# Differential attention: the score products of the two components alternate per block of 512 keys

## The chip, the cores and the metric

One core of one Trainium2 chip runs the whole step. The metric is the device time in microseconds (us), the lower the better; comparisons are made between runs of both kernels on the same chip.

## The reference

Two layers of a streaming encoder run over 1024 prompt rows and 64 sample rows (a second stream, with 256 cached keys). The first layer holds the mixer that is touched here, differential attention with 4 heads: each head has two components of 64 query and key columns, and one set of 128 value columns.

```python
def diff_core(q, k, v, lam, mask):
    s = jnp.einsum('bqhmd,bkhmd->bhmqk', q, k).astype(jnp.float32) * (A_DH ** -0.5)
    if mask is not None:
        s = jnp.where(mask, s, -jnp.inf)
    p = jax.nn.softmax(s, axis=-1)
    a = p[:, :, 0] - lam * p[:, :, 1]
    return jnp.einsum('bhqk,bkhe->bqhe', a.astype(v.dtype), v)
```

In the prompt the mask lets a row see all chunks of 64 keys up to its own; the sample rows see their 256 cached and 64 new keys. Around it stand projections, a pooling mixer, windowed attention in the second layer, and a gated FFN after each; they are not changed.

## The kernel before

The program is written out by hand for each engine, which runs its own list in order; semaphores tie them together (`S("name")`). The stage works on 36 pairs p of a row tile t and a head h, in the order of `PAIRS`: tiles 7, 6, 5, 4 (1024, 896, 768, 640 keys), tile 8 (the 64 sample rows, 320 keys), then tiles 3, 2, 1, 0 (512 to 128 keys), four heads each.

The steps of a pair:

- **TensorE, `scores(p)`**: queries (128 rows) times keys for each component m. Component 0 lies on partitions 0 to 63 of the operands, component 1 on partitions 64 to 127, so the two use different halves of the array's rows. The products are f32, and each shows in the profile as two passes, each a weight load and a matmul (L1857). Blocks hold up to 512 keys, one PSUM bank each. In the last block of a prompt tile a small bf16 product adds the mask (L1859). The pair's component m raises `at_s0` or `at_s1` when its last product is done.
- **VectorE**: `maxes` takes the negated row maximum of a component (L1303), `combine` takes reciprocals of both sums and one step for the factor, then forms E0 + c E1 (L1315 to L1322). Its order for step p is maximum 0 of p, combination of p-1, maximum 1 of p.
- **ScalarE**: `exps` takes both exponentials with their row sums (L840; the sum is read by an instruction of its own, and `at_exp0` or `at_exp1` rises then), then copies of transposed weights of p-1 (L857), then the output of p-3 (L868, L872).
- **TensorE again**: `values(p-2)` (L1888), then `probs(p-1)`, the transposes of the combined weights, which wait for the combination (L1873).

So TensorE's order is scores of p, values of p-2, transposes of p-1. Four PSUM banks belong to the scores. A pair with more than 512 keys takes two banks for each component, all four; it can only begin when the exponentials of the pair before have read them. With up to 512 keys a component takes one bank, two pairs fit, and the wait is for the exponential of two pairs before. `before` in `scores` is that count; each component waited for its own exponential alone:

```python
before = p if p and (two_banks(p) or two_banks(p - 1)) else p - 1
if before > 0:
    pe.wait_ge(S(f"at_exp{m}"), before)
```

After the stage come the output projection and the FFN, whose products take most of the kernel's time.

Of the kernel before, what the change touches and what calls it, by code (L numbers as in the profile page):

```python
# [57 lines left out]
def build(nc, io):  # L58
    ctx = ExitStack()
    with ctx:  # L60
# [11 lines left out]
        def at(name, off, shape, dt=F32):  # L72
            return nc.alloc_sbuf_tensor_at(name, shape, dt, offset=off)
# [22 lines left out]
        qT = at("qT", R1, [P, A_H, R])  # L96
        kT = at("kT", R1 + 17408, [P, A_H, R])
# [9 lines left out]
        kAll = at("kAll", RK, [P, A_H, PAST + DEC])  # L107
# [48 lines left out]
        def small(name, shape, dt=F32):  # L156
            nonlocal o
            size = int(np.prod(shape[1:])) * (2 if dt == BF16 else 4)
            t = at(name, o, shape, dt)
            o += (size + 31) // 32 * 32  # L160
            return t
# [13 lines left out]
        maskL = small("maskL", [P, P], BF16)  # L175
        maskR = small("maskR", [P, 2, 256], BF16)
# [27 lines left out]
        PS = ctx.enter_context(nc.psum_tensor("PS", [P, 8, 512], F32))  # L204
# [8 lines left out]
        def rows_of(t):  # L213
            return slice(P * t, P * t + ROWS[t])
# [4 lines left out]
        def products(s, k, nk, wh, wl, xh, xl):  # L219

            for n, (w, x) in enumerate(((wh, xh), (wh, xl), (wl, xh))):
                for c, (a, width) in enumerate(CHUNKS):
                    last = nc.tensor.matmul(PS[:, 3 * s + c, 0:width], w, x[:, a:a + width],  # L223
                                            start=(k == 0 and n == 0), stop=(k == nk - 1 and n == 2))
            return last
# [3 lines left out]
        def S(name):  # L229

            if name not in made:
                made[name] = ctx.enter_context(nc.semaphore(name))
            return made[name]
# [101 lines left out]
        def two_banks(p):  # L335

            return KEYS[PAIRS[p][0]] > 512
# [1385 lines left out]
        def _(pe):  # L1723
# [107 lines left out]
            for st in range(2):  # L1831
                for g in range(4):
                    last = nc.tensor.transpose(PS[0:HIST, 6 + st, g * P:(g + 1) * P], ue[:, g, st, :], ident[:, :])
# [4 lines left out]
            for b in range(2):  # L1838
                for h in range(A_H):
                    last = nc.tensor.transpose(PS[:, 4 + b, h * P:(h + 1) * P], kcn[:, b, h * P:(h + 1) * P], ident[:, :])  # L1840
# [3 lines left out]
            def scores(p):  # L1844
                t, h = PAIRS[p]
                nq, L = ROWS[t], KEYS[t]
                for m in range(2):
                    before = p if p and (two_banks(p) or two_banks(p - 1)) else p - 1
                    if before > 0:
                        pe.wait_ge(S(f"at_exp{m}"), before)  # L1850
                    half = slice(64 * m, 64 * m + 64)
                    for a in range(0, L, 512):
                        w = min(512, L - a)
                        masked = t < 8 and a + w == L
                        out = PS[0:nq, 2 * m + (a // 512 if two_banks(p) else p % 2), 0:w]
                        keys = kT[half, h, a:a + w] if t < 8 else kAll[half, h, a:a + w]
                        last = nc.tensor.matmul(out, qT[half, h, rows_of(t)], keys, start=True, stop=not masked)  # L1857
                        if masked:
                            last = nc.tensor.matmul(out[:, w - 64:w], maskL[half, :], maskR[half, 0, 192:256],  # L1859
                                                    start=False, stop=True)  # L1860
                    last.then_inc(S(f"at_s{m}"), 1)

            def probs(p):
                t, h = PAIRS[p]
# [28 lines left out]
            for p in range(NP_ + 2):  # L1893
                if p < NP_:
                    scores(p)
                if p >= 2:
                    if p == 2:
                        pe.wait_ge(S("ue_ev"), 1)
                        pe.wait_ge(S("vc_in"), 16)
                    values(p - 2)  # L1900
                if 1 <= p <= NP_:
                    if p == 1:
                        pe.wait_ge(S("kc_ev"), 3)
                    probs(p - 1)
            for t in range(RT):
# [7 lines left out]
                for h in range(A_H):  # L1913
                    last = nc.tensor.transpose(PS[:, 4 + t % 2, h * P:h * P + nr], oN[0:nr, t, h, :], ident[0:nr, 0:nr])  # L1914
# [4 lines left out]
                if t < 4:  # L1919
                    k = OUTP[0]["ks"][t]  # L1920
                    last = products(0, t, KT, whi_op[0][:, 0, k, :], wlo_op[0][:, 0, k, :], xn0[0][:, k, :], xn0[1][:, k, :])
# [219 lines left out]
            for j, (a, n) in enumerate(((0, 4), (4, 4), (8, 1))):  # L2141
                if j == 2:
                    pe.wait_ge(S("oi_vn"), 1)
                for i in range(n):
                    t = a + i
                    last = nc.tensor.transpose(PS[0:ROWS[t], 6 + j % 2, i * P:(i + 1) * P], vz_o[:, rows_of(t)], ident[:, :])
# [144 lines left out]
```

## Time and profile before

| | before |
|---|---|
| time, median of 3 runs | 2531.14 us (2526.54 to 2532.52) |
| span of the profiled execution | 2530.6 us (the page gives no other time for it) |
| PE busy | 2454.9 us, 97% |
| PEld busy | 2373.9 us, 94% |
| DVE busy | 1393.0 us, 55% |
| ACT busy | 810.7 us, 32% |

In a timeline neighbouring instructions of one engine with the same line and tiles are merged into one row, with their count; a row's length then runs from the first start to the last end.

### The profile page before, as it was taken

How to read it: one execution, taken by the hardware profiler on the slowest of the kernel's cores; microseconds unless marked ns; L12 is line 12 of the kernel's file. 1: busy time of each engine (PE TensorE's matmuls, PEld its weight loads, DVE VectorE, ACT ScalarE, POOL GpSimd, SP SyncE). 2: the span in 40 equal slices, each digit the busy share in tenths (PEclk: the TensorE clock that was granted, in tenths of full speed). 3: DMA queues.
4: the chain of work that ended last, by engine and by line, in shares of the span. 5: the costliest groups of instructions: out<-in, count | busy, mean ns of one | idle time of the engine just before them, and what ended most of it. 6: DMA issues, size and time to landing. Idle time of an engine off the chain costs nothing.

```text
span 2530.6 us, 36238 instructions
## 1 busy us (share of the span) xinstructions
PE 2454.9 (97%) x14953; PEld 2373.9 (94%) x14953; DVE 1393.0 (55%) x1961; ACT 810.7 (32%) x1394; POOL 161.3 (6%) x107
## 2 busy tenths in 40 slices
PE   8998987999999999999999989999999999999998
PEld 7997656999999999999999978899999999999998
DVE  4436564455555555555574577445555565555557
ACT  4324574222222222222145466323222222212224
POOL 3434001000000000000040000000000000000003
PEclk9999898999999999999999989899999999999999
DMA  5112000112110101111002100112111111011101
GB/s 150 51 51 71 10 9 26 42 51 84 33 50 33 50 33 50 50 50 37 30 2 79 28 1 2 34 34 84 51 50 34 49 33 50 33 50 50 50 1 73
DMA packets 107743, 110.43 MB, mean 44 GB/s; under 512 B 3032, under 2 KB 97663, under 8 KB 107660
## 3 DMA queue, kind: packets, MB, share of 16 engines
q1 hardware_dynamic: 102724, 106.81, 13.3%
q10 hardware_dynamic: 4936, 2.47, 0.4%
q8 instruction: 57, 0.93, 0.2%
q14 instruction: 26, 0.21, 0.0%
HBM read 99.92 MB, written 9.42 MB: 43 GB/s over the span
## 4 chain that ended last, share of the span: by engine, by line
PE 81%; DVE 1%; ACT 1%; issue 0%; ACTq 0%; DVEq 0%
PE PS L223 73%; PE PS L2212 2%; PE PS L2167 1%; PE PS L2195 1%; PE PS L2015 1%; PE PS L2066 1%; PE PS L2225 0%; PE PS L2027 0%; PE PS L259 0%; PE PS L285 0%; ACT zs_o L703 0%; PE PS L1914 0%; DVE resid L1707 0%; DVE resid L1690 0%; ACT E L1116 0%
## 5 line engine op out<-in xcount | busy, mean ns | idle before, releaser
L223 PE MATMUL PS<-xhi,uphi_f 128*128 128x364 f32 x2064 | 456.9, 330 | 0.0
L223 PE MATMUL PS<-xhi,uplo_f 128*128 128x364 f32 x2064 | 455.8, 329 | 0.0
L223 PE MATMUL PS<-xlo,uphi_f 128*128 128x364 f32 x2064 | 455.7, 329 | 0.0
L223 PEld LDWEIGHTS PS<-xhi,uphi_f 128*128 128x128 f32 x2064 | 358.3, 188 | 0.9
L223 PEld LDWEIGHTS PS<-xhi,uplo_f 128*128 128x128 f32 x2064 | 358.6, 188 | 0.0
L223 PEld LDWEIGHTS PS<-xlo,uphi_f 128*128 128x128 f32 x2064 | 358.3, 188 | 0.0
L1494 DVE TENSOR_TENSOR resid<-PS,resid 128x728 f32<-128x728 f32 x320 | 216.8, 719 | 181.6 <-PE PS L223 181.6
L223 PE MATMUL PS<-hhi_f,dhi_f 128*128 128x364 f32 (+1 forms) x1008 | 222.9, 330 | 2.2 <-DVE hlo_f L1190 2.2
L223 PE MATMUL PS<-hlo_f,dhi_f 128*128 128x364 f32 (+1 forms) x1008 | 223.0, 330 | 0.0
L223 PE MATMUL PS<-hhi_f,dlo_f 128*128 128x364 f32 (+1 forms) x1008 | 222.8, 329 | 0.0
L223 PE MATMUL PS<-xhi,whi 128*128 128x364 f32 (+1 forms) x888 | 198.7, 332 | 0.4 <-DVE wlo L1190 0.4
L223 PE MATMUL PS<-xhi,wlo 128*128 128x364 f32 (+1 forms) x888 | 196.4, 330 | 0.0
L223 PE MATMUL PS<-xlo,whi 128*128 128x364 f32 (+1 forms) x888 | 196.1, 329 | 0.0
L958 ACT COPY edge<-ext_f 128x4 f32 (+1 forms) x86 | 17.1, 198 | 532.3 <-DVE ext_f L1420 532.3
L223 PEld LDWEIGHTS PS<-hhi_f,dhi_f 128*128 128x128 f32 x1008 | 175.1, 188 | 2.7 <-DVE hlo_f L1190 2.5
L1428 DVE SCALAR_TENSOR_TENSOR c_f<-ext_f,par,c_f 128x1090 f32<-128x1090 f32 x86 | 116.3, 1352 | 110.7 <-ACT c_f L703 110.7
L223 PEld LDWEIGHTS PS<-hhi_f,dlo_f 128*128 128x128 f32 x1008 | 175.4, 188 | 0.0
L223 PEld LDWEIGHTS PS<-hlo_f,dhi_f 128*128 128x128 f32 x1008 | 175.3, 188 | 0.0
L223 PEld LDWEIGHTS PS<-xhi,whi 128*128 128x128 f32 x888 | 153.7, 188 | 2.4 <-DVE wlo L1190 1.0
L223 PEld LDWEIGHTS PS<-xhi,wlo 128*128 128x128 f32 x888 | 154.5, 188 | 0.0
L223 PEld LDWEIGHTS PS<-xlo,whi 128*128 128x128 f32 x888 | 154.4, 188 | 0.0
L1415 DVE COPY ext_f<-par 128x2 f32 (+1 forms) x86 | 14.5, 169 | 242.2 <-PE PS L223 242.1
(279 smaller groups left out, 3142.6 us busy)
## 6 DMA issues: line engine op xcount, KB each, us to landing
graw<-in_w_up SPq DMA_DIRECT2D x22, 1024.0 KB, 5.1
vraw<-in_w_up SPq DMA_DIRECT2D x22, 1024.0 KB, 5.1
draw<-in_w_down SPq DMA_DIRECT2D x22, 1024.0 KB, 5.0
wraw<-in_w_in_even SPq DMA_DIRECT2D x16, 512.0 KB, 3.9
wraw<-in_w_in_odd SPq DMA_DIRECT2D x10, 512.0 KB, 4.3
wraw<-in_w_out_even SPq DMA_DIRECT2D x8, 512.0 KB, 4.1
wraw<-in_w_out_odd SPq DMA_DIRECT2D x8, 512.0 KB, 4.0
out_y_prompt<-yN SPq DMA_DIRECT2D x8, 512.0 KB, 3.8
```

Of the source, the lines that this page charges most:

```text
L223: last = nc.tensor.matmul(PS[:, 3 * s + c, 0:width], w, x[:, a:a + width], start=(k == 0 and n == 0), stop=(k == nk - 1 and n == 2))
L958: nc.scalar.copy(edge[:, :, :, bass.ds(col, 1)], b.ext[:, s, 960:EXT].rearrange("p (a c) -> p a c", c=66)[:, :, 64:66].unsqueeze(3))
L1415: nc.vector.tensor_copy(e[:, 2 + SEQ:4 + SEQ].unsqueeze(2), par[:, 3 * l + 2, :].rearrange("p (i t) -> p i t", i=2)[:, :, bass.ds(T + FT * ...
L1428: nc.vector.scalar_tensor_tensor(out=c, in0=e[:, 1:EXT - 1], scalar=par[:, 3 * l, bass.ds(col + 44, 1)], in1=c, op0=ALU.mult, op1=ALU.add) ...
L1494: last = tt(dst, src, dst, ALU.add)
L2015: last = nc.tensor.matmul(PS[:, y_bank(c, k), 0:w], wt[:, n, col], h[:, n, a:a + w], start=(n == 0 and m == 0), stop=(n == 1 and m == 2))
L2066: last = nc.tensor.matmul(PS[:, 3 + c, 0:width], w[:, 1, k, :], y, start=(k == 0 and n == 0), stop=(k == KT - 1 and n == 2))
L2167: last = nc.tensor.matmul(PS[0:nq, 2 * v + par_, jj * 256 + c0:jj * 256 + c1], q2T[half, 2 * b + jj, rows_of(t)], keys, start=jj == 0, sto ...
L2195: last = nc.tensor.transpose(PS[0:bs, 4 + kt, i * P:i * P + nq], E2[0:nq, v, i, kt * P:kt * P + bs], ident[0:nq, 0:nq])
L2212: last = nc.tensor.matmul(PS[0:nq, 6, i * C_DH:(i + 1) * C_DH], PT2[0:bs, v, kt, i, 0:nq], vals, start=kt == kts[0], stop=kt == 1)
```

## The change

In `scores(p)` the loop over components was the outer one and the loop over blocks of 512 keys the inner one. Now both waits stand ahead of everything, the loop over blocks is the outer one, and within a block first component 0's product, then component 1's is issued; the two mask products follow behind the last block's products. Both semaphores are attached to the last product of their component, as before. Banks, operands, shapes and the number of instructions stay the same.

```diff
--- before.py
+++ after.py
@@ -1844,21 +1844,25 @@
             def scores(p):
                 t, h = PAIRS[p]
                 nq, L = ROWS[t], KEYS[t]
+                before = p if p and (two_banks(p) or two_banks(p - 1)) else p - 1
+                if before > 0:
+                    for m in range(2):
+                        pe.wait_ge(S(f"at_exp{m}"), before)
+                halves = [slice(64 * m, 64 * m + 64) for m in range(2)]
+                for a in range(0, L, 512):
+                    w = min(512, L - a)
+                    masked = t < 8 and a + w == L
+                    outs = [PS[0:nq, 2 * m + (a // 512 if two_banks(p) else p % 2), 0:w] for m in range(2)]
+                    last = [None, None]
+                    for m, half in enumerate(halves):
+                        keys = kT[half, h, a:a + w] if t < 8 else kAll[half, h, a:a + w]
+                        last[m] = nc.tensor.matmul(outs[m], qT[half, h, rows_of(t)], keys, start=True, stop=not masked)
+                    if masked:
+                        for m, half in enumerate(halves):
+                            last[m] = nc.tensor.matmul(outs[m][:, w - 64:w], maskL[half, :], maskR[half, 0, 192:256],
+                                                       start=False, stop=True)
                 for m in range(2):
-                    before = p if p and (two_banks(p) or two_banks(p - 1)) else p - 1
-                    if before > 0:
-                        pe.wait_ge(S(f"at_exp{m}"), before)
-                    half = slice(64 * m, 64 * m + 64)
-                    for a in range(0, L, 512):
-                        w = min(512, L - a)
-                        masked = t < 8 and a + w == L
-                        out = PS[0:nq, 2 * m + (a // 512 if two_banks(p) else p % 2), 0:w]
-                        keys = kT[half, h, a:a + w] if t < 8 else kAll[half, h, a:a + w]
-                        last = nc.tensor.matmul(out, qT[half, h, rows_of(t)], keys, start=True, stop=not masked)
-                        if masked:
-                            last = nc.tensor.matmul(out[:, w - 64:w], maskL[half, :], maskR[half, 0, 192:256],
-                                                    start=False, stop=True)
-                    last.then_inc(S(f"at_s{m}"), 1)
+                    last[m].then_inc(S(f"at_s{m}"), 1)
 
             def probs(p):
                 t, h = PAIRS[p]
```

## Rows read from the trace of the kernel before

**Rows 1.** Windows of the two parts of the stage; columns are named in the first.
```profile
core 0: us, PE busy (x) PEld busy (x) DVE busy (x) ACT busy (x) POOL busy (x), PEclk, DMA share, GB/s
...
270.00:340.00 70.00, 69.51 (x415) 49.14 (x411) 46.64 (x70) 46.19 (x116) 0.00 (x0) 1.00 0.00 1
352.00:393.00 41.00, 30.26 (x205) 18.99 (x202) 28.07 (x70) 32.35 (x115) 0.00 (x0) 1.00 0.11 34
```

**Rows 2.** Timeline, a pair with 896 keys: start us, us, engine, line, count.
```profile
291.74 1.91 PE L1857 MATMUL PS<-kT,qT 64*128 64x512 f32 x5
...
292.71 0.19 ACT L840 ACTIVATION_READ_ACCUMULATOR E<-PS,nm 128x1 f32 x1
...
293.57 1.09 DVE L1303 TENSOR_REDUCE nm<-PS 128x1 f32<-128x896 f32 x1 [1.80 <-PE PS L1859]
...
294.68 1.83 PE L1888 MATMUL PS<-vN,AT 128*128 128x128 f32 x14
...
295.08 1.15 DVE L1322 SCALAR_TENSOR_TENSOR comb<-E,cc 128x896 f32<-128x896 f32 x1
...
296.15 1.09 DVE L1303 TENSOR_REDUCE nm<-PS 128x1 f32<-128x896 f32 x1
...
296.35 0.93 PE L1873 MATMUL PS<-ident,comb 128*128 128x128 f32 x7
...
297.21 1.91 PE L1857 MATMUL PS<-kT,qT 64*128 64x512 f32 x5
...
298.18 0.19 ACT L840 ACTIVATION_READ_ACCUMULATOR E<-PS,nm 128x1 f32 x1
```

**Rows 3.** Timeline, the last pair with 1024 keys.
```profile
274.30 2.04 PE L1857 MATMUL PS<-kT,qT 64*128 64x512 f32 x5
...
275.40 0.19 ACT L840 ACTIVATION_READ_ACCUMULATOR E<-PS,nm 128x1 f32 x1
...
275.64 0.18 PEld L1857 LDWEIGHTS PS<-kT,qT 64*128 64x128 f32 x1 [0.19 <-ACT E L840]
...
276.35 1.22 DVE L1303 TENSOR_REDUCE nm<-PS 128x1 f32<-128x1024 f32 x1 [2.00 <-PE PS L1859]
...
280.44 1.95 PE L1857 MATMUL PS<-kT,qT 64*128 64x512 f32 x5
...
281.45 0.19 ACT L840 ACTIVATION_READ_ACCUMULATOR E<-PS,nm 128x1 f32 x1
```

**Rows 4.** Timeline, the first three pairs, with 1024 keys.
```profile
252.69 3.55 PE L1857 MATMUL PS<-kT,qT 64*128 64x512 f32 x7
...
255.87 0.26 PE L1859 MATMUL PS<-maskR,maskL 64*128 64x64 bf16 x1
...
258.75 3.17 PE L1857 MATMUL PS<-kT,qT 64*128 64x512 f32 x6 [1.84 <-ACT E L840]
...
259.64 0.19 ACT L840 ACTIVATION_READ_ACCUMULATOR E<-PS,nm 128x1 f32 x1
...
266.43 3.92 PE L1857 MATMUL PS<-kT,qT 64*128 64x512 f32 x7
...
270.29 1.23 DVE L1303 TENSOR_REDUCE nm<-PS 128x1 f32<-128x1024 f32 x1 [4.75 <-PE PS L1859]
```

**Rows 5.** Timeline, a pair with 512 keys, and the other layer's score products.
```profile
362.09 1.13 PE L1857 MATMUL PS<-kT,qT 64*128 64x512 f32 x4
...
1505.64 1.13 PE L2167 MATMUL PS<-kd,q2T 64*128 64x256 f32 x8
```

**Rows 6.** Timeline, a pair with 640 keys and the next one's start.
```profile
327.12 1.49 PE L1857 MATMUL PS<-kT,qT 64*128 64x512 f32 x5
...
331.41 1.65 PE L1857 MATMUL PS<-kT,qT 64*128 64x512 f32 x5
...
332.12 0.19 ACT L840 ACTIVATION_READ_ACCUMULATOR E<-PS,nm 128x1 f32 x1
```

**Rows 7.** Windows around the first fall of the granted clock; columns as in rows 1.
```profile
256.54:259.95 3.41, 1.56 (x6) 0.71 (x5) 2.05 (x2) 2.33 (x4) 0.00 (x0) 1.00 0.51 154
260.00:262.00 2.00, 2.00 (x6) 1.09 (x5) 0.52 (x1) 0.00 (x0) 0.00 (x0) 0.50 0.00 0
```

## The prediction

> **What bounds the kernel now.** I read the page's slices first, to find the stage that the change touches: it is the attention of the first layer, some 150 us of 2531, ahead of a long run in which TensorE hardly ever idles, so a delay in this stage moves the end by as much. Then the stage's windows [rows 1]: while the 16 longest pairs run (keys over two banks, 1024 down to 640) TensorE is busy for 69.51 of 70 us; in the short pairs it is busy for 30.26 of 41 us. "Busy" says nothing of what limits, so I went to the timeline of one pair in the steady part [rows 2], a 128-row tile with 896 keys, and followed who starts whom:
>
> - 291.74 the first component's score products start, right after the transposes of the pair before;
> - 293.57 VectorE takes the first component's maximum (1.09 us), then the reciprocal and the combination of the pair *before* (starts 295.08, ends 296.23), then the second component's maximum, to 297.24;
> - 296.35 the transposes of the pair before, which need that combination, end into the next scores at 297.21. One pair takes 297.21 - 291.74 = 5.47 us;
> - 292.90 (292.71 + 0.19) is the end of the exponential of the second component of the pair before. Only then may this pair's second component overwrite its two banks. The next one ends at 298.37.
>
> So the first component starts 1.16 us before its sibling may. That this wait is real is seen in the pair with 1024 keys: its second component's weight load at 275.64 is released by ScalarE's exponential [rows 3], while its first had been running since 274.30.
>
> **The change, part by part.** It has three parts.
>
> *Issue order.* The array already runs the two halves side by side. In the first pair of all no wait applies, and there the row of seven score passes begins and ends its starts ahead of the first component's mask at 255.87, though the first component has only four passes [rows 4]: three passes of the second had overtaken the mask. In the pairs with one bank the four passes of 512 columns take 1.13 us together, and in the other layer, whose loop alternates already, eight passes of 256 columns take 1.13 us as well [rows 5]; one after the other they would need about twice that. So alternating can only bring the second component forward. What waits for the second component is its maximum, and VectorE comes to that only after the combination: 293.57 against 296.15. Value: nothing, hidden behind 2.6 us of VectorE work; without that cover it would be worth at most the 1.16 us by which the second now lags. The first component's own passes keep their spacing (eight alternating passes show no slowing [rows 5]), so its maximum starts 1.83 us after the scores, as now. The number and size of products, masks and weight loads are unchanged. The masks of both components come last; the first one's now stands behind the other's products. In the alternating loop of the other layer that costs nothing that shows [rows 5]; I take 0, bounds 0 and 0.2 us a pair (one mask).
>
> *The waits move together.* Both waits for the exponentials of the previous pair now stand ahead of the first product. The first component's scores, and everything behind them in TensorE's order (the value products of two pairs before, the transposes of the pair before), wait for the second exponential. TensorE's own work is not late by itself, but the loop is: the next first maximum needs the scores, the combination is queued on VectorE behind that maximum, the second maximum behind the combination, the exponential behind the second maximum, and the next scores behind the exponential. Every link can be read from the rows of before, since the new loop is a path that the old trace already runs once:
>
> - 896 keys: scores at 291.74, second exponential ends at 298.37, plus 0.05 us until TensorE starts (275.59 to 275.64 [rows 3]): 6.68 us, where it is 5.47 now. +1.21 us a pair.
> - 1024 keys: 274.30 to 281.64 plus 0.05 is 7.39 us, now 280.44 - 274.30 = 6.14 [rows 3]. +1.25.
> - 640 keys [rows 6]: 327.12 to 332.31 plus 0.05 is 5.24 us, now 4.29. +0.95.
> - 768 keys: the mean of its neighbours, +1.08.
>
> Does TensorE fit into the new loop? Scores 1.83, values 296.35 - 294.68 = 1.67, transposes 0.86: 4.4 of 6.68 us. The transposes start when the combination is done, 4.5 us after the scores, and end at 5.4, so 1.2 us before the next scores. They are no longer what releases them.
>
> *First pairs and the clock.* The granted clock falls from 1.00 to 0.50, its 1.2 GHz level, after a stretch in which TensorE was busy for 1.56 of 3.41 us, 46%; it is back at 1.00 from 270 on, after the third pair's scores, and holds there in the short pairs with 74% [rows 1, 7]. The second pair starts when the first's exponentials are done: now 258.75, then 259.83 + 0.05 = 259.88, +1.13 [rows 4]. It then meets the low clock (0.50 from 260 on). In a pair that begins at low clock the first maximum comes 270.29 - 266.43 = 3.86 us after the scores, against 276.35 - 274.30 = 2.05 at full clock [rows 3, 4], so a low pair takes 7.39 + 1.81 = 9.20 us. Second pair: 9.20 against 266.43 - 258.75 = 7.68, +1.52. Third: 9.20 against 274.30 - 266.43 = 7.87, +1.33 (at full clock 7.39, so -0.48). Fourth: +1.25.
>
> Sum: the four pairs with 1024 keys 1.13 + 1.52 + 1.33 + 1.25 = 5.2; with 896 keys 4 x 1.21 = 4.8; with 768 keys 4 x 1.08 = 4.3; with 640 keys 4 x 0.95 = 3.8 (the last hands on to a pair of one bank, which after a two-bank pair also waits for both). Together 18.2 us. The 19 pairs of one bank behind it wait for exponentials of two pairs before, long done; their order within the array is the same: 0.
>
> The new loop also opens gaps: from values to transposes 1.0 us and from transposes to scores 1.2 us, so the second half of a pair has TensorE busy for 0.9 of 3.1 us, where it was never idle. That is less than the stretches that were followed by the low clock. Scores at low clock cost 1.81 us more with 1024 keys, 1.58 with 896 (in proportion), 1.13 with 640. Bounds: none of the 12 pairs from 896 keys on, 0; all, 4 x (1.58 + 1.36 + 1.13) = 16.3 us. Mean over a pair TensorE is busy for 66%, nearer to the 74% that held than to the 46% that did not, and at low clock it would be busy almost throughout, as it was before the clock came back by 270. So I take two of the twelve, 3 us: total 21.2 us.
>
> The page gives the profiled execution's span, 2530.6 us, and no other time for it; the runs' median is 2531.1, so the two agree and I add to the median: 2552.
>
> **The rivals.**
>
> *Faster: TensorE is what bounds, and the scores get shorter.* TensorE has no gap in the long pairs, and the scores of both components take 294.68 - 291.74 = 2.94 us where the first alone needs 1.83. If the second exponential came early enough, each pair would give back 1.1 us: 16 x 1.1 = 18, time 2513. It needs that exponential to end before the transposes do, 1.16 us earlier than the trace has it at 896 keys and 1.34 us at 1024 (275.59 + 0.05 against 274.30). VectorE and ScalarE show nothing that would bring it forward.
>
> By the Trainium skill ("TensorE: Matmul & The Clock Gate", Part 3, The mechanism) matmuls keep program order in their starts and ends, so that only a loop that alternates the row groups would have them side by side. That rule speaks for the change; with it the old order would run all of the first component before the second. The trace disagrees, by the three passes ahead of the mask at 255.87.
>
> *No difference.* Halves overlap already, and the merged wait is hidden. It needs 1.2 us of slack in the loop, where VectorE works nearly without a pause from 293.57 to 297.24 [rows 2]. Time 2531.
>
> *The clock stays low through the long pairs.* 18.2 + 16.3 = 34.5 us: 2566.
>
> *The halves do not overlap in the new order.* Then both components come at the end of all eight passes: about 1.5 us more on each of 16 pairs (the first component's passes again, 1.83 less its start and mask), 24 us on top: 2576. The other layer's eight passes in 1.13 us speak against it [rows 5].
>
> **How the numbers follow.** A measurement of this kernel tells about 0.3%, 7.6 us, from no change. Chances: forecast 0.76, low clock throughout 0.08, no overlap 0.03 (all three slower by over 0.3%), faster 0.07, no difference 0.06. Likeliest 2552. Its own range: below, no fall of the clock and the third pair at full clock, 18.2 - 1.8 = 16.4, and some us for where later stretches meet the clock, 2543; above, half of the twelve pairs at low clock and the mask's 0.2 us on each, 2563. To keep what is left out near 2 in 10 the range goes up to the low-clock case: 2543 to 2566.
>
> **What would show it.** Right: in the pair with 896 keys the two components' first passes start within some hundredths of a microsecond of each other, 0.05 us after the second exponential; pair to pair 6.7 us; TensorE has two gaps of about 1 us a pair; VectorE's busy time is unchanged; the maximum of the second component still starts at the combination's end; the last combination is some 20 us later and the rest of the program is only shifted. Wrong: a second exponential that ends before the transposes (pair time near 4.3 us), a first maximum more than 2 us after the scores at full clock, or a granted clock of 0.5 over much of the long pairs.

## The result, and the profile after

The change makes the kernel slower: 2547.3 us median (2546.3 to 2553.9, 4 runs) against 2528.8 us (2526.4 to 2532.5, 4 runs), ratio 1.0082 with a 95% interval of 1.0070 to 1.0095. Forecast were 2552 us, 2543 to 2566, slower. The profiled execution took 2546.3 us, its span is 2544.5 us.

The timeline of the changed kernel, two pairs with 896 keys, which answer to [rows 2]:

```profile
298.81 0.19 ACT L840 ACTIVATION_READ_ACCUMULATOR E<-PS,nm 128x1 f32 x1
...
299.15 1.77 PE L1859 MATMUL PS<-kT,qT 64*128 64x512 f32 x8 [1.24 <-ACT E L840]
...
300.88 1.83 PE L1892 MATMUL PS<-vN,AT 128*128 128x128 f32 x14
300.97 1.09 DVE L1303 TENSOR_REDUCE nm<-PS 128x1 f32<-128x896 f32 x1 [3.10 <-PE PS L1862]
...
302.48 1.15 DVE L1322 SCALAR_TENSOR_TENSOR comb<-E,cc 128x896 f32<-128x896 f32 x1
...
303.54 1.08 DVE L1303 TENSOR_REDUCE nm<-PS 128x1 f32<-128x896 f32 x1
...
303.68 0.98 PE L1877 MATMUL PS<-ident,comb 128*128 128x128 f32 x7 [0.97 <-DVE comb L1322]
304.66 1.01 ACT L840 ACTIVATE E<-PS,nm 128x896 f32<-128x896 f32 x1 [1.41 <-DVE nm L1303]
305.57 0.19 ACT L840 ACTIVATION_READ_ACCUMULATOR E<-PS,nm 128x1 f32 x1
...
305.90 1.45 PE L1859 MATMUL PS<-kT,qT 64*128 64x512 f32 x6 [1.24 <-ACT E L840]
```

From the first score pass to the value products it is now 300.88 - 299.15 = 1.73 us, where it was 2.94 before. But what stands in the brackets has changed: TensorE idles for 0.97 us before the transposes, released by VectorE's combination, and for 1.24 us before the scores, released by ScalarE's exponential. From scores to scores it is 305.90 - 299.15 = 6.75 us instead of 5.47. The first maximum comes 1.82 us after the scores, where it came 1.83 after them.

Where the stage lost its time is seen in the starts of its groups of four pairs. Timeline of the kernel before, first scores of the groups with 768 and 640 keys and of the sample pairs (those of 1024 and 896 keys stand in [rows 3, 4], 252.69 and 280.44):

```profile
302.68 1.91 PE L1857 MATMUL PS<-kT,qT 64*128 64x512 f32 x5
...
322.54 1.78 PE L1857 MATMUL PS<-kT,qT 64*128 64x512 f32 x5
...
339.98 0.75 PE L1857 MATMUL PS<-kAll,qT 64*64 64x320 f32 x2
```

And of the changed kernel, all five:

```profile
251.07 3.44 PE L1859 MATMUL PS<-kT,qT 64*128 64x512 f32 x8
...
284.31 2.97 PE L1859 MATMUL PS<-kT,qT 64*128 64x512 f32 x8 [1.37 <-ACT E L840]
...
312.66 1.56 PE L1859 MATMUL PS<-kT,qT 64*128 64x512 f32 x8 [1.24 <-ACT E L840]
...
339.45 1.35 PE L1859 MATMUL PS<-kT,qT 64*128 64x512 f32 x8 [1.11 <-ACT E L840]
...
361.18 0.76 PE L1859 MATMUL PS<-kAll,qT 64*64 64x320 f32 x4 [0.81 <-ACT E L840]
```

| four pairs with | before, us | after, us | lost | forecast |
|---|---|---|---|---|
| 1024 keys | 27.75 | 33.24 | 5.5 | 5.2 |
| 896 keys | 22.24 | 28.35 | 6.1 | 4.8 |
| 768 keys | 19.86 | 26.79 | 6.9 | 4.3 |
| 640 keys | 17.44 | 21.73 | 4.3 | 3.8 |

That is 22.8 us, against 18.2 forecast for the loop and 3 for the clock. The windows of the changed kernel show the clock's part; columns as in [rows 1]:

```profile
284.30:288.10 3.80, 3.79 (x14) 2.18 (x15) 0.78 (x1) 1.50 (x5) 0.00 (x0) 0.56 0.00 0
318.90:322.30 3.40, 3.40 (x12) 2.02 (x13) 0.50 (x1) 1.32 (x5) 0.00 (x0) 0.50 0.00 0
332.50:336.00 3.50, 3.50 (x15) 2.15 (x14) 0.98 (x2) 1.04 (x5) 0.00 (x0) 0.51 0.00 0
276.80:361.20 84.40, 61.05 (x387) 44.43 (x387) 42.65 (x65) 44.95 (x115) 0.00 (x0) 0.92 0.00 1
```

From the fourth pair on, TensorE is busy for 61.05 of 84.40 us, 72%, and three times its scores meet a granted clock near 0.5, the lower of its two levels: that is why the group at 284.31 begins with eight passes in 2.97 us instead of 1.77. The pairs concerned take 1.2 to 1.4 us more; a shorter fall at 356 us costs 0.3.

The median moved by 18.4 us and the long pairs by 22.8. Three things lie between the two. The short pairs, forecast unchanged, took 64.5 us from the first sample scores to the first transpose of the outputs, against 65.8 before (why is not settled). The stage began 1.6 us earlier in this execution (251.07 against 252.69). And the rest of the program, from that first transpose to the end, is not of one length. Windows of before, then of after:

```profile
405.80:2530.60 2124.80, 2094.07 (x12848) 2066.47 (x12848) 1177.10 (x1654) 608.41 (x934) 57.40 (x39) 0.98 0.13 41
```

```profile
425.70:2544.50 2118.80, 2088.74 (x12848) 2061.61 (x12848) 1176.79 (x1654) 608.44 (x934) 56.87 (x39) 0.99 0.13 41
```

The same 12848 matmuls take 6.0 us less, at a granted clock of 0.99 instead of 0.98. In the profiles of the kernels below this part takes 2119 to 2121 us in seven and 2125 us in three, without relation to their edits. Together 22.8 - 1.3 - 1.6 - 6.0 = 13.9 us, the difference of the two spans (2544.5 and 2530.6). So the difference of two spans is good to some 6 us here, and a median taken over longer and shorter executions to a few; pair times carry the argument. The two lowest times of each kernel, 2526.4 and 2526.5 against 2546.3 and 2546.4, lie 19.9 us apart, which is 22.8 less the 1.3 and the 1.6.

### The profile page after: what moved, and what is told of

It reads as the page before. It is cut to its first block, busy times and chain, and to the rows that moved or that the text cites. A ratio compares the mean times of both kernels' runs of the same rounds, so it can differ in the third digit from the quotient of the medians.

```text
span 2544.5 us, 36273 instructions
## 1 busy us (share of the span) xinstructions
PE 2439.0 (96%) x14953; PEld 2362.8 (93%) x14953; DVE 1393.2 (55%) x1961; ACT 810.7 (32%) x1394; POOL 162.0 (6%) x107
## 4 chain that ended last, share of the span: by engine, by line
PE 81%; DVE 2%; ACT 1%; issue 0%; ACTq 0%; DVEq 0%
PE PS L223 73%; PE PS L2216 2%; PE PS L2171 1%; PE PS L2199 1%; PE PS L2019 1%; PE PS L2070 1%; PE PS L2229 0%; PE PS L2031 0%; ACT E L1116 0%; PE PS L259 0%; PE PS L285 0%; ACT zs_o L703 0%; PE PS L1918 0%; DVE resid L1707 0%; DVE wlo L1190 0%
```

## The experiments

Each ratio is to the kernel before, run beside the experiment. Two theories stood at the start. W: the cost is the merged wait, which puts the second exponential into the loop. O: alternating the products costs by itself.

**Waits merged, old order of products.**

```diff
-                for m in range(2):
-                    before = p if p and (two_banks(p) or two_banks(p - 1)) else p - 1
-                    if before > 0:
-                        pe.wait_ge(S(f"at_exp{m}"), before)
+                before = p if p and (two_banks(p) or two_banks(p - 1)) else p - 1
+                if before > 0:
+                    for m in range(2):
+                        pe.wait_ge(S(f"at_exp{m}"), before)
+                for m in range(2):
                     half = slice(64 * m, 64 * m + 64)
```

> The old order of products, component 0 whole and then component 1, with both waits ahead of the first product. Theory W (the cost is the merged wait, which puts the second exponential into the loop of scores, first maximum, combination, second maximum, exponential): as slow as the change, 2545 to 2550 us, 6.7 to 6.8 us from one pair's scores to the next with 896 keys. Rival O (alternating the products is what costs: the halves disturb each other or the first mask comes late): back near the kernel before, under 2535 us, 5.5 us a pair.

2547.9 us median, ratio 1.0077 (1.0064 to 1.0091). Its timeline:

```profile
298.98 1.95 PE L1858 MATMUL PS<-kT,qT 64*128 64x512 f32 x7 [1.24 <-ACT E L840]
...
300.78 1.09 DVE L1303 TENSOR_REDUCE nm<-PS 128x1 f32<-128x896 f32 x1 [3.08 <-PE PS L1860]
...
305.72 1.74 PE L1858 MATMUL PS<-kT,qT 64*128 64x512 f32 x6 [1.24 <-ACT E L840]
```

305.72 - 298.98 = 6.74 us a pair, and the first maximum 1.80 us after the scores. The merged wait alone costs as much as the whole change; without alternation the products overlap too. W holds as far as this goes.

**Alternating, with the second wait ahead of component 1's first product alone.**

```diff
-                if before > 0:
-                    for m in range(2):
-                        pe.wait_ge(S(f"at_exp{m}"), before)
...
                     for m, half in enumerate(halves):
+                        if a == 0 and before > 0:
+                            pe.wait_ge(S(f"at_exp{m}"), before)
```

> The new order of products, but the wait for the second exponential stands ahead of component 1's first product alone. Theory W: component 0's first block (0.96 us with 896 keys) runs ahead of that wait, its second block is queued behind it; the second exponential ended 1.16 us after the scores' start in the kernel before, so the first maximum comes 0.2 to 0.4 us later than there: 5.7 to 5.9 us a pair, 3 to 6 us over the kernel before, 2532 to 2535 us, about three quarters of the loss gone. Rival O: as slow as the change, 2545 to 2550 us.

2544.5 us, ratio 1.0070 (1.0058 to 1.0082), and 304.25 - 297.60 = 6.65 us a pair. This was a miss: three quarters of the loss should have gone, and almost none went. The timeline:

```profile
297.60 2.34 PE L1858 MATMUL PS<-kT,qT 64*128 64x512 f32 x6
...
298.57 0.19 ACT L840 ACTIVATION_READ_ACCUMULATOR E<-PS,nm 128x1 f32 x1
...
298.81 0.30 PEld L1858 LDWEIGHTS PS<-kT,qT 64*128 64x128 f32 x4 [0.92 <-ACT E L840]
...
299.57 0.19 PE L1861 MATMUL PS<-maskR,maskL 64*128 64x64 bf16 x1
299.77 0.81 PE L1858 MATMUL PS<-kT,qT 64*128 64x384 f32 x2
...
300.63 1.09 DVE L1303 TENSOR_REDUCE nm<-PS 128x1 f32<-128x896 f32 x1 [3.00 <-PE PS L1861]
...
304.25 1.12 PE L1858 MATMUL PS<-kT,qT 64*128 64x512 f32 x2
```

The scores did start at 297.60, ahead of the exponential's end at 298.76, and component 0's mask, the product that carries its signal, ended at 299.76. But VectorE's maximum began at 300.63, 0.05 us after the end of component 1's last block (300.58), which stands ahead of that mask in the list. So alternation has a price of its own once the waits are apart. My guess was that a product gives its signal only when the products ahead of it in the program are done; the next run tests that.

**The same, with component 0's mask ahead of component 1's last block.**

```diff
                         last[m] = nc.tensor.matmul(outs[m], qT[half, h, rows_of(t)], keys, start=True, stop=not masked)
-                    if masked:
-                        for m, half in enumerate(halves):
+                        if masked:
                             last[m] = nc.tensor.matmul(outs[m][:, w - 64:w], maskL[half, :], maskR[half, 0, 192:256],
```

> As waits_split, but component 0's mask product, which carries its signal, is issued ahead of component 1's last block. Theory G (a product's signal is given only when the products ahead of it in the program are done: in waits_split the first mask ended at 299.76 us of the profile and VectorE started at 300.63, when component 1's mask was done at 300.61): now only component 1's first block stands ahead of the signal, the first maximum starts 2.3 to 2.5 us after the scores with 896 keys instead of 3.0, a pair takes 6.0 to 6.1 us instead of 6.65, and the time is 2535 to 2540 us. Rival H (VectorE started late there for another reason than the order of signals): the place of the mask in the list changes nothing, 6.65 us a pair, 2543 to 2546 us.

```profile
291.24 2.34 PE L1858 MATMUL PS<-kT,qT 64*128 64x512 f32 x6
...
293.21 0.19 PE L1860 MATMUL PS<-maskR,maskL 64*128 64x64 bf16 x1
...
293.64 1.09 DVE L1303 TENSOR_REDUCE nm<-PS 128x1 f32<-128x896 f32 x1 [2.37 <-PE PS L1860]
...
294.07 0.19 PE L1860 MATMUL PS<-maskR,maskL 64*128 64x64 bf16 x1
...
297.27 1.91 PE L1858 MATMUL PS<-kT,qT 64*128 64x512 f32 x4
```

The first maximum starts 2.40 us after the scores, a pair takes 297.27 - 291.24 = 6.03 us, as theory G had it, and now VectorE starts while component 1 is still at work. It starts 0.06 us after the end of the six passes at 293.58, which stand ahead of the mask in the list and take in component 1's first block. The time is 2541.4 us (2534.1 to 2541.4, 5 runs), ratio 1.0048 (1.0034 to 1.0062): the median is 1.4 us above the range that I gave, the direction and the pair are right. The trace is of the shortest of the five executions. Its 16 long pairs take 93.6 us against 103.3 in waits_split, and the lowest times of the two kernels differ by the same 9.7 us; that the medians differ by only 3.1 is not explained. 0.6 us a pair hung on the place of one small product. The other 0.6 us over the kernel before (6.03 against 5.47) goes with component 0's second block, which still stands behind the wait; no run takes that apart.

**The change, with idle products in the gaps.** From the fourth pair to the sixteenth, four products of the identity with ones stand ahead of the wait for the combination and four ahead of that for the second exponential; their results are overwritten.

```diff
                     for m in range(2):
+                        if m and 3 <= p < 16:
+                            for _ in range(4):
+                                nc.tensor.matmul(PS[:, 0, 0:P], ident[:, :], ones[:, :], start=True, stop=True)
                         pe.wait_ge(S(f"at_exp{m}"), before)
...
+                if 3 <= p < 16:
+                    F = FIRST_FILL[p]
+                    pe.wait_ge(S("at_tev"), F - 1)
+                    for _ in range(4):
+                        nc.tensor.matmul(PS[:, 4 + F % 2, 0:P], ident[:, :], ones[:, :], start=True, stop=True)
                 pe.wait_ge(S("at_comb"), p + 1)
```

> The change, with idle products (identity times ones, results overwritten) in the two gaps of each pair from the fourth to the sixteenth: four ahead of the transposes and four ahead of the wait for the second exponential, 0.9 us each at full clock. Theory C (part of the loss is scores that meet the low clock after a gap: at 284, 319, 333 and 356 us of the profile after): those falls are gone, all pairs with 896 keys take 6.75 us, those with 768 keys 6.05 us, those with 640 keys 5.3 us; 3 to 5 us faster than the change, 2542 to 2545 us. Rival (the clock has no part, the loop is all of it): no gain or, as the fillers drain ahead of the transposes and the scores, up to 3 us slower than the change, 2547 to 2550 us.

2545.2 us, ratio 1.0071 (1.0058 to 1.0083), 0.2 us above the range of theory C. The window from its fourth pair to the end of the sixteenth:

```profile
278.00:357.50 79.50, 75.50 (x579) 60.97 (x580) 42.66 (x65) 45.02 (x115) 0.00 (x0) 1.00 0.01 1
```

The granted clock is 1.00 throughout, and the 13 pairs take 79.5 us instead of 84.4. A pair with 896 keys takes 6.68 us instead of 6.75, since the scores start sooner behind running products; over 13 pairs that is some 0.9 us. So in the profiled executions about 4 of the 4.9 us were the clock's. In the medians it is 2.1 us, within what the rest of the program varies. Nor has every execution as many falls: the profile of waits_merged has one fall from the fourth pair on, not four, and 81.4 us for the same 13 pairs. Its loop is as long, but it leaves TensorE idle for 0.46 us ahead of the transposes, where the changed kernel has 0.97. The loop, 6.7 us a pair, is untouched.

**The change, with both maxima ahead of the combination** in the long pairs.

```diff
-                    maxes(p, [0])
+                    maxes(p, [0, 1] if two_banks(p) else [0])
                 if p >= 1:
                     combine(p - 1)
-                if p < NP_:
+                if p < NP_ and not two_banks(p):
                     maxes(p, [1])
```

> The change, with VectorE taking both maxima of a long pair ahead of the combination of the pair before. Theory W: the second exponential then ends about 5.3 us after the scores' start with 896 keys (1.83 + two maxima 2.2 + an exponential that waits for the first, 1.2, and 0.14 to the start), but the combination comes 1.1 us later, and the transposes behind it end 6.6 us after the scores' start and hold the next scores instead. So 6.6 against 6.75 us a pair, 1 to 3 us faster than the change, 2544 to 2547 us. Rival (the order on VectorE has no part in the loop): 2547 us or more, with no other releaser of the scores than ScalarE.

2547.0 us, ratio 1.0076 (1.0063 to 1.0088), 6.46 us a pair, at the upper end of the range:

```profile
296.19 1.15 DVE L1322 SCALAR_TENSOR_TENSOR comb<-E,cc 128x896 f32<-128x896 f32 x1
296.76 0.20 ACT L840 ACTIVATION_READ_ACCUMULATOR E<-PS,nm 128x1 f32 x1
...
297.39 0.98 PE L1877 MATMUL PS<-ident,comb 128*128 128x128 f32 x7 [1.76 <-DVE comb L1322]
...
298.31 1.13 PE L1859 MATMUL PS<-kT,qT 64*128 64x512 f32 x4
```

The second exponential is ready at 296.96, but the scores start at 298.31, right behind the transposes, which waited for the combination. One loop had only been exchanged for another. In its profile the granted clock stays at 1.00 from 273 us to the end of the long pairs, and the 16 of them take 101.0 us against 110.1. The median does not show that gain; each kernel has only one profile, so this stays open.

**Transposes and values one step later**, in five settings: TensorE does scores of p, values of p-3, transposes of p-2, ScalarE copies p-2 and puts out p-4. The cut below shows TensorE's list, then ScalarE's.

```diff
-                    values(p - 2)
-                if 1 <= p <= NP_:
+                    values(p - 3)
+                if 2 <= p <= NP_ + 1:
...
-                    probs(p - 1)
+                    probs(p - 2)
...
-                if 1 <= p <= NP_:
-                    probs_out(p - 1)
-                if p >= 3:
-                    head_out(p - 3)
+                if 2 <= p <= NP_ + 1:
+                    probs_out(p - 2)
+                if p >= 4:
+                    head_out(p - 4)
```

On the change:

> The change, with the same shift by one step. Theory W (scores, first maximum, combination, second maximum, second exponential, next scores; the transposes have no part in it): 6.7 to 6.8 us a pair with 896 keys, the long pairs gain nothing, 2543 to 2549 us, less only by what the short pairs gain. Rival: a pair takes under 6 us, and the time falls as in later_before.

2550.1 us, ratio 1.0097 (1.0083 to 1.0110). A pair with 896 keys still takes 6.75 us, so the transposes have no part in the new loop. The time is 1.1 us above the range; what the shift costs in the short pairs and at the end I had not counted. From the first sample scores to the first transpose of the outputs this profile has 68.3 us, that of the change 64.5.

On the change, with both maxima first:

> The change, with the shift by one step and with both maxima of a long pair ahead of the combination. Theory W: combination and transposes are both out of the loop, which is then scores, two maxima, the second exponential: 1.83 + 0.05 + 1.09 + 1.1 + 1.2 (it starts when the first is done) + 0.14, 5.3 to 5.4 us with 896 keys, about 6.0 with 1024; 1.3 us less on each of 16 pairs than the change, 2523 to 2530 us. Rival (no such loop; max_first gained only 0.3 us a pair, so neither link matters): 6.4 us a pair or more, 2540 us or more.

```profile
286.50 1.77 PE L1859 MATMUL PS<-kT,qT 64*128 64x512 f32 x8 [0.58 <-ACT E L840]
...
288.32 2.09 DVE L1303 TENSOR_REDUCE nm<-PS 128x1 f32<-128x896 f32 x2 [1.45 <-PE PS L1862]
...
291.39 0.20 ACT L840 ACTIVATION_READ_ACCUMULATOR E<-PS,nm 128x1 f32 x1
...
291.73 1.13 PE L1859 MATMUL PS<-kT,qT 64*128 64x512 f32 x4 [0.58 <-ACT E L840]
```

5.23 us a pair, 2527.2 us, ratio 1.0002 (0.9993 to 1.0011). The time is that of the kernel before again, with the merged wait and the alternation still in place: it was the length of the loop behind the wait that cost. That the two cost nothing any more does not follow; the last run below has the same shift and order of maxima without them.

With the shift kept to the long pairs (ending at the second sample pair) it gains nothing more:

> later_max_first with the shift by one step kept to the long pairs: at the second sample pair TensorE and ScalarE catch up, and from there on the order is that of the kernel before. Theory W: 5.24 us a pair with 896 keys as in later_max_first, and the extra step at the end of the stage (there some 2.5 us more from the last scores to the last value product) is gone: 1 to 3 us under later_max_first, 2524 to 2527 us, just under the kernel before. Rival: the short pairs had gained from the shift too, and nothing is won over 2527 us.

2527.0 us, ratio 0.9998 (0.9989 to 1.0007), on the edge between the two expectations. By the gain, 0.2 us where theory W had 1 to 3, it is the rival that holds.

On the kernel before:

> The kernel before, with transposes and value products of a pair issued one step later on TensorE, and their copies and outputs one step later on ScalarE. Theory W (before, the loop was scores of component 0, first maximum, combination, transposes, next scores; 5.47 us with 896 keys): the combination made in a step is no longer waited for in it, component 0's loop becomes scores, maximum, exponential, 4.2 us, and TensorE's own work of 4.4 to 5 us sets the pair: 4.5 to 5.0 us a pair, 8 to 14 us faster, 2515 to 2521 us, more if the short pairs gain too. Rival T (TensorE's 100% was its bound already): no gain, 5.4 to 5.5 us a pair, 2526 to 2531 us.

2530.5 us, ratio 1.0008 (0.9999 to 1.0017). Theory W was wrong, and Rival T had the time right. The scores of three pairs, with the value products behind two of them, and the window of its long pairs:

```profile
291.62 2.25 PE L1857 MATMUL PS<-kT,qT 64*128 64x512 f32 x5
...
294.91 2.05 PE L1888 MATMUL PS<-vN,AT 128*128 128x128 f32 x16
...
297.66 1.80 PE L1857 MATMUL PS<-kT,qT 64*128 64x512 f32 x6
...
300.06 1.83 PE L1888 MATMUL PS<-vN,AT 128*128 128x128 f32 x14
...
302.59 1.12 PE L1857 MATMUL PS<-kT,qT 64*128 64x512 f32 x2
```

```profile
270.00:340.00 70.00, 69.53 (x402) 49.11 (x401) 43.49 (x66) 44.46 (x111) 0.00 (x0) 0.96 0.00 1
```

TensorE is busy for 69.53 of 70 us (the granted clock is below 1.00 only up to 276 us), but the pairs are not alike. The four with 896 keys take 6.67, 5.12, 6.04 and 4.93 us, at full clock. In the last two the way from the first score pass to the value products is 294.91 - 291.62 = 3.29 us and 300.06 - 297.66 = 2.40 us, in the first two 3.82 and 2.27; values and transposes take 2.5 to 2.9 in each. What differs is how far component 1's products lag behind component 0's, and the second exponential sets that. The one that the third pair waits for ends at 293.13, 1.51 us after its scores start, and 1.51 + 1.78 = 3.29; for the fourth pair it ends at 298.28, and 0.62 + 1.78 = 2.40. In the kernel before it was 1.16 + 1.78 = 2.94. So TensorE counts as busy while one half of its rows works and the other waits, and its "100%" hid a wait for the second exponential. The shift took the combination out of the loop and left that wait in.

With both maxima first as well, still in the old order and with separate waits:

> The kernel before (component 0 whole, then component 1, each behind its own wait) with the shift by one step and both maxima ahead of the combination, so that only the order of products and the waits differ from later_max_first. Theory P (with its own wait, component 1 starts over 1 us behind component 0, the halves run alone for that time, and TensorE is full with 2.9 + 1.7 + 0.9 us): 5.3 to 5.5 us a pair with 896 keys, TensorE busy throughout, 2526 to 2531 us, no faster than later_max_first. Rival (the merged waits still cost there): 4.6 to 5.0 us a pair, under 2522 us.

```profile
285.11 0.20 ACT L840 ACTIVATION_READ_ACCUMULATOR E<-PS,nm 128x1 f32 x1
...
285.32 1.98 PE L1857 MATMUL PS<-kT,qT 64*128 64x512 f32 x7
...
287.59 2.05 PE L1888 MATMUL PS<-vN,AT 128*128 128x128 f32 x16
...
290.34 1.23 PE L1857 MATMUL PS<-kT,qT 64*128 64x512 f32 x3
```

2523.5 us (2519.1 to 2528.0, 12 runs), ratio 0.9983 (0.9974 to 0.9993), the best version of the study, by 0.2%. Neither expectation met it: the four pairs with 896 keys take 5.12, 5.12, 5.01 and 4.79 us. Theory P supposed that component 1 stays over 1 us behind. With both maxima first the two exponentials follow each other at once, and the second has ended (285.31) when the scores start (285.32); the scores of both components take 287.59 - 285.32 = 2.27 us in the old order of products.

Against later_max_first only the waits and the order of products differ. There the scores are shorter, 1.73 us (288.23 - 286.50), but they wait 0.58 us for the exponential. The first sample scores, later_max_first and then this kernel:

```profile
337.40 0.76 PE L1859 MATMUL PS<-kAll,qT 64*64 64x320 f32 x4 [0.88 <-ACT E L840]
```

```profile
328.67 1.09 PE L1857 MATMUL PS<-kAll,qT 64*64 64x320 f32 x4
```

The stages began at 253.07 and 252.31, so the 16 long pairs take 84.3 us with the merged wait and the alternation, and 76.4 without. 5.4 of those 8.0 us lie in the four pairs with 1024 keys, where the granted clock of later_max_first is at 0.50 for longer. The medians differ by 3.7 us (ratios 1.0002 and 0.9983). So even with the shorter loop the change costs something, 0.9 us on the four pairs with 896 keys; how much of it is the merged wait and how much the alternation no run takes apart.

## Why the prediction was right

**The loop.** The steps that I had read as a path through the old trace became the new loop: 6.68 us forecast, 6.75 measured with 896 keys. With the other lengths it is the same, 7.39 forecast and 7.48 measured with 1024 keys, 5.24 and 5.32 with 640. The 0.07 us is in the last link: from the exponential's end (305.76) to the scores it is 0.14 us where TensorE stands idle, not 0.05. Both ways round it was tested: the merged wait alone brings the loss (waits_merged), and shortening what lies in the loop brings the time of the kernel before back with the wait in place (later_max_first).

**Issue order worth nothing.** As the change has it, yes: 6.74 us a pair without alternation, 6.75 with. As a general statement it fell. With separate waits the alternation costs 6.65 - 5.47 = 1.2 us a pair, half of which (6.65 - 6.03) hangs on where the first mask stands. I gave that move 0 to 0.2 us; behind the merged wait it is 0.02 (1.82 against 1.80 us from scores to the first maximum).

**The first pairs.** Forecast +5.2 us with two pairs at low clock, measured +5.5.

**The clock.** Two of the twelve later pairs, 3 us, was the allowance; three full falls and a small one cost about 4, and the filled gaps confirm the place. The term was a little too small. That the number of falls came so near is in part luck: nothing in the prediction says how many there will be, and the profile of waits_merged, with the same loop, has one.

**The total.** 2552 was 4.7 us too high against the median. 2.3 us of it is the base: I added to 2531.1, the median of three runs, and with the fourth it is 2528.8. I had said that this median and the profile's span, 2530.6, agree; but a run's time is 1.8 us longer than its span (2546.3 and 2544.5 in the changed kernel), so the profiled execution of before was one of the longest, near 2532.4. The rest is the sum, 21.2 against 18.4, less 0.3 by rounding. The long pairs in the profiled executions lost what I had added up and slightly more, 22.8 us. Against that stand the short pairs, 1.3 us shorter where I had put nothing, and an earlier start of the stage, 1.6 us. Luck has a part in so near a total: the terms for the long pairs were short by 1.6 us, and what was not forecast took 2.9 us away.

**The range.** Its own upper end, 2563, counts twice the low pairs that stand in the 21.2 us already. From its terms it should have been 2531 + 18.2 + 8.2 + 3.2, about 2561. The range in use went up to 2566, so nothing hung on it.

**The rivals.** "TensorE bounds" needed the second exponential 1.2 us earlier; it didn't come. Its premise had a true side: brought that early, by the shift and the order of the maxima, it makes the scores 2.27 us instead of 2.94 and a pair 5.0 to 5.1 us instead of 5.47 (later_old_order_max_first). "No difference" fell with 6.75 us a pair, "the clock stays low" with a mean of 0.92 from the fourth pair on, "no overlap" with eight passes in 1.77 us. By the rule of the Trainium skill ("TensorE: Matmul & The Clock Gate", Part 3, The mechanism) matmuls keep program order in their starts and ends. For the starts this did not hold here: three passes came ahead of the mask at 255.87. The signals did keep it: VectorE took up the first mask's signal at 300.63 in waits_split and at 293.64 in split_mask_early, when the products ahead of that mask in the program had ended (300.58 and 293.58).

## What to carry to other kernels

A wait that is moved ahead of work which did not need it is priced by the loop it closes, not by the wait's length: follow the buffer's next reader, everything queued ahead of the second reader on its engine, and back to the writer; here the old trace already contained that path. An engine that is 100% busy can still be waiting, where products on one half of TensorE's rows cover a wait of the other half: look at how long one group of work takes there when nothing holds it (2.27 us here, against 2.94). Taking the combination out of the loop gained nothing alone, and with both maxima first as well it gained 0.2%; that order of maxima alone was tried on the changed kernel only. And where two streams are interleaved on TensorE, put the product that carries the first stream's signal ahead of the second stream's work.

## What was not expected of the hardware

- Products on different halves of the rows overtake each other in their starts (three passes ahead of a mask that stood before them, 255.87 us of the kernel before), but a product's semaphore signal waits for earlier ones of the program: a mask that ended at 299.76 us was seen by VectorE at 300.63, after the other half's last block had ended at 300.58. With that block behind it in the list, VectorE started at 293.64, 0.24 us after the mask's end. The ends of products are modelled in the profile; the starts of VectorE are not.
- With TensorE idle, the scores followed the exponential's end by 0.14 us; with idle products running up to the wait (filled), pairs with 896 keys took 6.68 us instead of 6.75.
- Twelve profiles of the same remaining program (12848 matmuls) took 2119 to 2125 us, with the granted clock at 0.98 or 0.99 over it.
